# Handovers of a two-layer decoder trunk: low parts last, a two-pass router, a quartered first tile

**Profile.** One profiled execution on the slowest core, in us unless ns is written; L12 is line 12 of the kernel. 1 busy time (PEld: TensorE's weight loads), 2 busy tenths in 40 slices (PEclk: granted clock), 3 DMA queues, 4 the chain that ended last, 5 costly groups with the idle time before them and its releaser, 6 DMA issues.

```text
span 1902.3 us, 28024 instructions
## 1 busy us (share of the span) xinstructions
PE 1853.1 (97%) x11100; PEld 1613.4 (85%) x11104; DVE 1432.6 (75%) x1212; ACT 1133.7 (60%) x972; POOL 0.2 (0%) x4
## 2 busy tenths in 40 slices
PE   7999999999999999999999999999999999999996
PEld 6899998999978999996888888888888887888885
DVE  4685577544466665768889889888898888888987
ACT  5444444343436444445777777777677777777774
POOL 0000000000000000000000000000000000000000
PEclk9999999999999999999999999999999999999998
DMA  7633444554436333454998989989989899899993
GB/s 313 230 144 133 156 177 178 188 187 176 181 144 251 134 139 139 171 206 160 369 364 325 369 335 356 381 323 368 362 333 369 328 361 352 328 365 357 347 362 151
DMA packets 36026, 504.69 MB, mean 265 GB/s; under 512 B 3968, under 2 KB 4096, under 8 KB 5248
## 3 DMA queue, kind: packets, MB, share of 16 engines
q1 hardware_dynamic: 34960, 498.07, 69.5%
q10 hardware_dynamic: 1008, 5.77, 0.8%
HBM read 502.78 MB, written 1.05 MB: 265 GB/s over the span
## 4 chain that ended last, share of the span: by engine, by line
PE 79%; DVE 7%; DMA 7%; ACT 4%; issue 3%; SPq 0%; DVEq 0%; ACTq 0%
PE PS L345 14%; PE PS L347 13%; PE PS L346 13%; PE PS L331 11%; PE PS L333 10%; PE PS L332 10%; DMA raw<-wstream 7%; DVE w_lo L1117 4%; ACT w_hi L828 3%; PE PS L715 1%; PE PS L741 1%; PE PS L483 1%; PE PS L515 1%; PE PS L498 1%; PE PS L784 0%
## 5 line engine op out<-in xcount | busy, mean ns | idle before, releaser
L1117 DVE TENSOR_TENSOR w_lo<-raw,w_hi 128x2048 fp32r<-128x2048 f32 x472 | 1077.1, 2290 | 322.7 <-ACT w_hi L828 320.8
L828 ACT ACTIVATE w_hi<-raw 128x2048 fp32r<-128x2048 f32 x472 | 901.9, 1915 | 343.7 <-PE PS L347 181.2
L331 PE MATMUL PS<-xT_hi,w_hi 128*128 128x256 f32 x1456 | 419.1, 288 | 7.0 <-DVE w_lo L1117 6.1
L332 PE MATMUL PS<-xT_lo,w_hi 128*128 128x256 f32 x1456 | 412.3, 283 | 0.0
L333 PE MATMUL PS<-xT_hi,w_lo 128*128 128x256 f32 x1456 | 412.2, 283 | 0.0
L345 PE MATMUL PS<-w_hi,xT_hi 128*128 128x512 f32 x896 | 355.1, 396 | 2.6 <-DVE xT_lo L1556 1.5
L347 PE MATMUL PS<-w_hi,xT_lo 128*128 128x512 f32 x896 | 349.6, 390 | 0.0
L346 PE MATMUL PS<-w_lo,xT_hi 128*128 128x512 f32 x896 | 349.0, 390 | 0.0
L331 PEld LDWEIGHTS PS<-xT_hi,w_hi 128*128 128x128 f32 x1456 | 279.5, 192 | 18.8 <-issue 14.5
L332 PEld LDWEIGHTS PS<-xT_lo,w_hi 128*128 128x128 f32 x1456 | 279.7, 192 | 0.2
L333 PEld LDWEIGHTS PS<-xT_hi,w_lo 128*128 128x128 f32 x1456 | 279.5, 192 | 0.0
(11 more groups left out here) (246 smaller groups left out, 1326.6 us busy)
## 6 DMA issues: line engine op xcount, KB each, us to landing
raw<-wstream SPq DMA_DIRECT2D x236, 2048.0 KB, 8.8
soft<-ln ACTq DMA_DIRECT2D x4, 1024.0 KB, 6.3
X<-x SPq DMA_DIRECT2D x1, 1024.0 KB, 4.9
out<-X ACTq DMA_DIRECT2D x2, 512.0 KB, 2.7
cst<-consts SPq DMA_DIRECT2D x1, 906.0 KB, 11.0
sm<-small SPq DMA_DIRECT2D x1, 729.0 KB, 12.7
bufA<-router ACTq DMA_DIRECT2D x1, 512.0 KB, 3.4
rg<-constb SPq DMA_DIRECT2D x1, 335.0 KB, 11.4
```

Source lines behind the costliest of these rows:

```text
L331: mm(o, wh, rhs_hi[:, k, :], start=(k == 0), stop=False)
L332: mm(o, wh, rhs_lo[:, k, :], start=False, stop=False)
L828: activate(w_hi[:, at % RING], raw_half(at // 2 % RING, at % 2), ACT.Copy).then_inc(hi_done, 1)
L1117: v.tensor_tensor(w_lo[:, at % RING], raw_half(at // 2 % RING, at % 2), w_hi[:, at % RING], ALU.subtract).then_inc(lo_done, 1)
```

**Timings so far.**

| what | us |
|---|---|
| median of 3 runs (lowest, highest) | 1907.62 (1906.16, 1909.39) |
| profiled execution, its span | 1904.11, 1902.3 |
| TensorE busy / VectorE / ScalarE | 1853.1 (97%) / 1432.6 (75%) / 1133.7 (60%) |
| first tile's first product starts | 15.27, after 5.58 idle |
| distance of products of 256 columns: until 18.2 us, later | 0.21, 0.12 |
| TensorE's wait for `w_lo` at line 414 (compression tiles), first 80 us | 1.4 in 2 waits |
| old split of the router's weights on VectorE (L1163), from 863.53 | 1.22 |
| router's first product starts (L688), last starts (L690) | 867.20, 870.04 |

**Computes.**

```python
for l in range(DEPTH):                       # DEPTH = 2
    m = token_mixer(x, w_in[l], ...)         # attention, short conv and retention branches, gated
    x = layer_norm(ALPHA * x + m, ln1_g[l], ln1_b[l])
    if l % 2 == 0:
        f = swiglu(x, ffn_gate[0], ffn_up[0], ffn_down[0])       # width 3584
    else:
        f = moe_swiglu(x, moe_router[0], ...)                    # top 2 of 8 experts
    x = layer_norm(ALPHA * x + f, ln2_g[l], ln2_b[l])

def moe_swiglu(x, w_router, ...):
    logits = x @ w_router                    # (256, 1024) @ (1024, 8)
    top_v, top_i = lax.top_k(logits, TOP_K)
    ...
```

**Modification.**

- The first unit of a stage (both mixers, the dense stage) issues all products with `xT_hi` first, and those with `xT_lo` at the end of each half.
- `stay_busy` after the transposes has 3 products in place of 6; 12 are issued ahead of the first transposes.
- The very first sub-tile is split in four pieces, and the first products wait for a piece each.
- The final down-projection of the FFN finishes one half (512 columns) of the second token tile before the other, and VectorE adds and takes statistics of each half when it is there.
- The router's weights are 16 columns wide (8 high, 8 low): one pass over `xT_hi`, one over `xT_lo`, and a product with a folding matrix adds the two. Their split stands ahead of the normalisation.

```diff
+            def fm_first(bank, slot, n, ready=None):
+                o = PS[:, bank, n * T:(n + 1) * T]
+                for k in range(DK):
+                    if ready:
+                        ready(k)
+                    at = slice(k * 2 * P + n * P, k * 2 * P + (n + 1) * P)
+                    mm(o, w_hi[:, slot, at], xT_hi[:, k, :], start=(k == 0), stop=False)
+                    mm(o, w_lo[:, slot, at], xT_hi[:, k, :], start=False, stop=False)
+                return o
+            def fm_first_low(o, slot, n):
+                for k in range(DK):
+                    ...
+                    last = mm(o, w_hi[:, slot, at], xT_lo[:, k, :], start=False, stop=(k == DK - 1))
+                return last
+            def first_unit(n, bank, slot, ready=None):
+                pe.wait_ge(xT_hi_rdy, 2 * TT * (n + 1))
+                pe.wait_ge(xT_rdy, 2 * TT * n + 1)
+                o = fm_first(bank, slot, 0, ready)
+                pe.wait_ge(xT_rdy, 2 * TT * (n + 1))
+                fm_first_low(o, slot, 0)
+                return fm_first_low(fm_first(bank, slot, 1), slot, 1)
...
             def last_pair(s, lhs, outs, ks, cols, b=None):
                 for t in range(TT):
+                    if t == 1 and b is not None:
+                        for o in outs[2:]:
+                            for n in range(2):
+                                last = tm_block([o], (s + n) % RING, lhs, ks[n], cols, False, n == 1)
+                                if o is outs[3]:
+                                    last.then_inc(sub_used, 1)
+                            if o is outs[2]:
+                                last.then_inc(half_ps, 1)
+                        break
...
                 if n:
-                    stay_busy(6)
+                    stay_busy(3)
...
             def router_logits():
+                pe.wait_ge(wr_rdy, 1)
+                pe.wait_ge(xT_hi_rdy, TT * 2 * 4)
+                pe.wait_ge(xT_rdy, TT * 2 * 3 + 1)
+                for k in range(DK):
+                    mm(PS[0:2 * NE, 0, 0:T], wr2[:, k, :], xT_hi[:, k, :], start=(k == 0), stop=False)
                 pe.wait_ge(xT_rdy, TT * 2 * 4)
-                pe.wait_ge(wr_rdy, 1)
                 for k in range(DK):
-                    mm(PS[:, 0, 0:T], wr_hi[:, k, :], xT_hi[:, k, :], start=(k == 0), stop=False)
-                    mm(PS[:, 0, 0:T], wr_hi[:, k, :], xT_lo[:, k, :], start=False, stop=False)
-                    last = mm(PS[:, 0, 0:T], wr_lo[:, k, :], xT_hi[:, k, :], start=False, stop=(k == DK - 1))
+                    last = mm(PS[0:2 * NE, 0, 0:T], wr2[:, k, :], xT_lo[:, k, :], start=False, stop=(k == DK - 1))
...
+            pe.wait_ge(warm_rdy, 1)
+            stay_busy(12)
             to_features(0)
...
+            def split_first():                # ScalarE; VectorE has its counterpart for w_lo
+                act.wait_ge(landed[0], 16)
+                for c in range(4):
+                    at = slice(c * SUB // 4, (c + 1) * SUB // 4)
+                    activate(w_hi[:, 0, at], raw[:, 0, at], ACT.Copy).then_inc(hi_done if c == 3 else part_hi, 1)
...
                 if n < 4:
                     if t == 0:
                         dve.wait_ge(tok_ps, n)
+                    elif n == 2:
+                        dve.wait_ge(half_ps, 1)
+                        chain.link(add_x(n, t, 0))
+                        stats(n, t, 0)
+                        dve.wait_ge(sub_used, NEXT[n])
+                        halves = (1,)
...
             def norm(n):                      # VectorE
+                if n == 3:
+                    dve.wait_ge(wr_hi_rdy, 1)
+                    v.tensor_tensor(wr2[:, :, NE:2 * NE], wr, wr2[:, :, 0:NE], ALU.subtract).then_inc(wr_rdy, 1)
                 for t in range(TT if n else 0):
                     norm_tokens(n, t)
-                if n == 3:
-                    dve.wait_ge(wr_hi_rdy, 1)
-                    v.tensor_tensor(wr_lo, wr, wr_hi, ALU.subtract).then_inc(wr_rdy, 1)
```

More of the change, by code:

```diff
@@ L98 @@
 C_FOLD = C_ONES + NC
-C_W = C_FOLD + ZN
+C_FOLD8 = C_FOLD + ZN
+C_W = C_FOLD8 + NE
 B_ID, B_MASK, B_CMP, B_LT, B_ONE = 0, 128, 384, 384 + TT * NC, 512 + TT * NC
@@ L150, in trunk @@
         act_lo = sb("act_lo", [P, DK, T], F32R)
+        wr2 = sb("wr2", [P, DK, 2 * NE], F32R)
         X = sb("X", [P, TT, D])
@@ L226, in trunk @@
         hT_lo = act_lo[:, :, :].rearrange("p a t -> p (a t)")[:, 0:512]
[L227 to L230, removed]
+        wr = bufA[:, 0, 0:DK * NE].rearrange("p (k c) -> p k c", k=DK)
+        logT = rg[0:2 * NE, 0, :]
+        fold8 = cst[0:2 * NE, C_FOLD8:C_FOLD8 + NE]
         landed = [sem(f"landed{i}") for i in range(RING)]
         hi_done, lo_done = sem("hi_done"), sem("lo_done")
+        part_hi, part_rdy, warm_rdy = sem("part_hi"), sem("part_rdy"), sem("warm_rdy")
         sub_used = sem("sub_used")
@@ L252, in trunk @@
         m_rdy, m_hi, m_lo = sem("m_rdy"), sem("m_hi"), sem("m_lo")
-        tok_ps = sem("tok_ps")
+        tok_ps, half_ps = sem("tok_ps"), sem("half_ps")
         var_rdy, std_rdy = sem("var_rdy"), sem("std_rdy")
@@ L395, in unit_free, with first_part @@
                                    unit_count(NU - 1, w) * l + unit_count(u - 2, w))
+                def first_part(k):
+                    if k % 2 == 0:
+                        pe.wait_ge(part_rdy, k // 2 + 1)
                 def proj(s, u):
+                    if s == 0:
+                        if l:
+                            sub_ready(base)
+                        first_unit(2 * l, PA[0], base % RING, None if l else first_part).then_inc(sub_used, 1)
+                        return
                     sub_ready(base + s)
@@ L598, in attention_between @@
                             weighted(j - 1)
-                pe.wait_ge(xT_rdy, TT * 2 * (2 * l + 1))
                 for s in range(MIX):
@@ L647, in up @@
                         sub_ready(s + n)
+                        if first and which == "gate" and n == 0:
+                            first_unit(1, banks[0], static[0] % RING).then_inc(sub_used, 1)
+                            continue
                         if not first:
@@ L669, in dense @@
                 static = [f0]
-                pe.wait_ge(xT_rdy, TT * 2 * 2)
                 up(0, f0, "gate", True)
@@ L694, in router_logits @@
                 for t in range(TT):
-                    last = nc.tensor.transpose(PS[:, 1, t * NE:(t + 1) * NE], logT[:, t * P:(t + 1) * P],
-                                               ident[0:NE, 0:NE])
+                    last = mm(PS[:, 1, t * NE:(t + 1) * NE], logT[:, t * P:(t + 1) * P], fold8, start=True, stop=True)
                 last.then_inc(log2_ps, 1)
@@ L828, in split @@
                 activate(w_hi[:, at % RING], raw_half(at // 2 % RING, at % 2), ACT.Copy).then_inc(hi_done, 1)
+            def split_first():
[3 more added lines that the diff above has]
+                    activate(w_hi[:, 0, at], raw[:, 0, at], ACT.Copy).then_inc(hi_done if c == 3 else part_hi, 1)
             def norm(n):
+                if n == 3:
+                    act.wait_ge(wr_in, 16)
+                    activate(wr2[:, :, 0:NE], wr, ACT.Copy).then_inc(wr_hi_rdy, 1)
                 for t in range(TT if n else 0):
@@ L836, in norm @@
                         split(NEXT[n] - 2 + t + RING)
-                if n == 3:
-                    act.wait_ge(wr_in, 16)
-                    activate(wr_hi, wr, ACT.Copy).then_inc(wr_hi_rdy, 1)
                 if n < 4:
@@ L1082, in _ @@
             act.wait_ge(const_rdy, 1)
+            activate(rstd[:, 0:1], eps[:, :], ACT.Copy)
             norm(0)
-            for s in range(RING):
+            split_first()
+            for s in range(1, RING):
                 split(s)
@@ L1097, in _ @@
             act.wait_ge(log_ps, 1)
-            activate(logT, PS[0:NE, 0, 0:T], ACT.Copy).then_inc(logT_rdy, 1)
+            activate(logT, PS[0:2 * NE, 0, 0:T], ACT.Copy).then_inc(logT_rdy, 1)
             act.wait_ge(router_exp, 1)
@@ L1118, in split, with split_first @@
                                 ALU.subtract).then_inc(lo_done, 1)
+            def split_first():
+                for c in range(4):
+                    at = slice(c * SUB // 4, (c + 1) * SUB // 4)
+                    if c < 3:
+                        dve.wait_ge(part_hi, c + 1)
+                    else:
+                        dve.wait_ge(hi_done, 1)
+                    v.tensor_tensor(w_lo[:, 0, at], raw[:, 0, at], w_hi[:, 0, at],
+                                    ALU.subtract).then_inc(part_rdy, 1)
+                dve.wait_ge(part_rdy, 4)
+                v.memset(mv[:, 0, 0:1], 0.0).then_inc(lo_done, 1)
             def add_x(n, t, c):
@@ L1143, in norm_tokens @@
                 chain.link(last)
+                halves = (0, 1)
                 v.bn_aggr(mv[:, t, :], bst[:, 2 * t:2 * t + 2, :].rearrange("p a b -> p (a b)")).then_inc(var_rdy, 1)
@@ L1625, in experts @@
```

(7 more changed lines are left out.)

**Outcome.** The kernel needs nearly the same time, 0.44% less.

| | before | changed |
|---|---|---|
| median of 13 runs, us (lowest, highest) | 1906.16 (1902.20, 1911.42) | 1898.97 (1893.73, 1903.11) |
| ratio, 95% interval | | 0.9956 (0.9944 to 0.9968) |
| profiled execution, its span, us | 1904.11, 1902.3 | 1898.85, 1897.0 |

The kernel is faster by 0.44%; of 1906.16 us that is 8.4 us, with an interval from 6.1 to 10.7. The two medians of the same runs lie 7.2 us apart, the two profiled spans 5.3.

The account below looks back on a forecast made before the run. TensorE, busy for 97% of the span, was taken to bound the kernel. Front 3.2, handovers 2.0, halves -0.1 and router 2.0 sum to 7.1 us: 1907.6 becomes 1900.5 us, between 1897.8 and 1903.6.

Parts of the forecast that it names:

- The front: Start of the kernel: splitting in quarters lets the first product start sooner; at most 3.3 us, taken as 3.2 us.
- the stream behind keeps the sum: Stages behind the changed places: being bound by TensorE, they keep the whole 7.1 us gained.
- the start at 12.1 us: Front: with quarters the first product can start at about 12.1 us instead of 15.27.
- a slow clock costs almost nothing: Front: with 14 products at 0.21 instead of 0.12 us the gain is almost as much, ending about 25.2 us.
- The fillers at the front: Front, products ahead of the first transposes: the fillers themselves add nothing.
- Low parts last: Dense stage and second mixer: low parts are wanted only after 16 products; 1.0 us each, 2.0 together.
- The strongest way to a slower kernel: Handovers, compression tiles: three fillers drop the clock, 4.3 us three times, front given back; near 1916 us; slower 0.03.
- The FFN's last tile by halves: After the FFN: VectorE's own queue is late, so nothing is won; two more chained steps cost 0.1 us.
- The router: Router: passes save 3.1 us, but VectorE's scaling limits the copy, from 871.52 to about 869.5; 2.0 us.

**Why the prediction was right in its mechanism and too sure of its size.**

The main cause of the measured outcome: TensorE's wait at three places became shorter, and up to the experts nothing behind took it back. In the traces of the kernel before and the changed kernel that is 2.72 us at the front, 1.94 us from there to the third normalisation, with the two handovers, and 2.11 us at the router, 6.77 us up to the first product of the experts. A part of each was put back alone in the changed kernel: the first sub-tile split whole again, without the fillers ahead of the transposes, costs 2.92 us there, low parts of x no longer last 2.27 us, and the router's 24 products 0.84 us. The timed ratios to the kernel before, 0.9977, 0.9972 and 0.9967 against 0.9956 for the whole change, stand in the same order, though their intervals overlap. The remaining 1.27 us of the router are argued from the trace: the split of its weights, once 1.22 us in VectorE's queue, is 0.22 us and comes earlier.

The prediction gave 7.1 us as the sum, 1900.5 us as the time and 1897.8 to 1903.6 as the range. The median measured is 1898.97 us. The fall by the ratio is 8.4 us (6.1 to 10.7), which taken from the 1906.16 us of the kernel before gives 1897.77 us, just below the range. Two steps failed. One is a term of the sum, the front: 3.2 us were forecast and 2.72 came. The other is the statement that the stream behind keeps the sum, being bound by TensorE, which put the rest of the kernel at exactly nothing. The first made the forecast too large, the second made the range too narrow. Of the 8.4 us the traces explain 6.77; where the other 1.6 us come from stays open. They are inside the interval. The three kernels with one part put back speak for chance: by their ratios they fell by 4.4, 5.3 and 6.3 us, and 6.77 us less what their part costs is 3.9, 4.5 and 5.9 us: only 0.4 to 0.8 us apart.

- **The front, forecast 3.2 us.** The place was right, the size was not: 2.72 us. The step that failed was the start at 12.1 us, with the sentence that a slow clock costs almost nothing because 12.1 plus 13.1 us of products is also about 25.2. The first product starts at 12.45, 0.35 us later than assumed. 16 products instead of the 14 of the kernel before come at a distance of 0.21 us, and from the first product to the read of the second sub-tile's result it is 13.34 us instead of 13.18. So the result is read at 25.79, and TensorE begins the third sub-tile at 25.53, not held up by that sub-tile's low part, which is ready at 25.13. In another trace with the same front the clock came back about 2 us later still, 25 products were slow, and the front gave only 1.83 us. The slow clock was taken as a fixed number, and it is not one.
- **The fillers at the front, forecast to add nothing.** Right. Without them the second sub-tile's result was read at 25.77 us, with them at 25.79. They run from 1.16 to about 6.1 us, and 4.42 us of idle time behind the transposes undo them: the granted clock is 0.52 between 14 and 16 us. The Trainium skill's page "TensorE: Matmul & The Clock Gate", section "What's actually happening", says that "the default state is throttled, and activity releases the throttle". The traces agree: with 19 products placed right ahead of the first real one the clock stayed at its higher level (2.4 GHz) and the products came every 0.12 us.
- **Low parts last, forecast 1.0 us at each of two handovers.** Right: 1.01 us from the last statistics to the first product of the dense stage (6.82 to 5.81 us). At the second mixer, from the first addition after the FFN to the first product, 14.91 us became 13.90 where FFN's last tile was finished as before, 1.01 us too. The order is what counts: with the old order and three fillers TensorE waited 1.18 us for the last low part, and each handover took 1.1 us more. The number of fillers is a smaller matter: three more cost 0.32 us at each. The strongest way to a slower kernel, a clock that falls at the handovers with fewer fillers and a front given back in the compression tiles, did not happen: the first products of the dense stage come every 0.12 us with three fillers, so the clock did not fall, and the front's gain, 2.66 us at the second sub-tile, is 2.72 us at the first normalisation, so the compression tiles between did not take it back.
- **The FFN's last tile by halves, forecast minus 0.1 us.** Right, minus 0.13 us. VectorE had no idle time before its second token tile, so giving it half a result sooner gives it nothing, and four alternating steps are slightly longer than two pairs.
- **The router, forecast 2.0 us.** Right, 2.11 us, and for the reason given: the copy of the logits, at 864.75 us, follows VectorE's scaling directly, while TensorE's result was ready at 863.57. With the 24 products put back, only 0.84 us was lost.
- **The stream behind keeps it, put at exactly nothing.** This step failed. The expert stage, with the same code in seven traces, took 1000.43 to 1007.15 us, and TensorE waits there. The spread goes with its wait for the low parts of the hidden values, 4.3 us in the shortest and 9.6 us in the longest of them; why that wait differs was not isolated. In the traces of the kernel before and the changed kernel this stage alone hid 1.45 of 6.77 us, and the thirteen runs of the changed kernel lie 9.4 us apart. The base was also off: the median of 3 runs was 1907.62 us, that of 13 runs 1906.16. A range of 5.8 us about a sum was too narrow for both.

**What to carry to other kernels.**

Before a handover is shortened, ask of each engine there whether it has idle time in brackets: the new order of products won because TensorE had waited for low parts (1.18 us with the old order and three fillers), and the halves lost because VectorE waited for nothing. Where two engines meet, the gain is what the later of the two queues gives, as at the router, where eight products less of 24 and the earlier start gave 0.84 us, and 1.27 us are left for a VectorE operation that shrank from 1.22 to 0.22 us and moved ahead. And when a change is worth a few microseconds of a long kernel, cut the traces at fixed places and compare stage by stage: the whole time carries the spread of stages that nobody touched.

**What the runs showed of the hardware.**

- Idle time of TensorE of only 1.9 us, ahead of its data in a busy stretch, was followed 0.5 us after it took up work again by a granted clock of 0.50, and about 16 products came at 0.21 instead of 0.12 us. Such a gap does not do it each time: behind 2.2 us of idle time ahead of the last scatter, the granted clock of the next microsecond was 0.50 in the changed kernel's trace (from 1879.70 us) and 1.00 in the trace with the old front (from 1884.15 us).
- How long the clock stays low differs from run to run: three traces with the same front, after 4.42, 4.42 and 4.23 us of idle time, have 19, 11 and 18 products between 16 and 18 us, and the granted clock is back at 1.00 at about 15.9, 18.0 and 16.1 us.
- The granted clock in the profile is not the whole truth at the start: in the kernel before it reads 1.00 from 15.2 to 18.2 us, while the 14 products there are 0.21 us apart. The distance of the products decides. Windows of the kernel before:

```profile
15.20:18.20 3.00, 2.93 (x14) 2.96 (x15) 2.55 (x2) 0.00 (x0) 0.00 (x0) 1.00 1.01 428
```
